# Depthwise convolution in a two-block transformer kernel: six of eight channel chunks on TensorE, two on VectorE

## The chip, the cores and the metric

The kernel runs on one core of one Trainium2 chip. The metric is the device time of one execution in microseconds (us); lower is better.

## What is computed

The kernel computes two transformer blocks for 256 tokens of width 1024 (stick-breaking and latent attention, a product-key expert layer, a differential attention with Fourier groups, two gated feed-forward layers). The change touches only the convolution module of the second block, which stands between those two feed-forward layers:

```python
def conformer_conv(h, pw1_w, pw1_b, dw_w, dw_b, ln_g, ln_b, pw2_w, pw2_b):
    a, g = jnp.split(h @ pw1_w + pw1_b, 2, axis=-1)
    u = a * jax.nn.sigmoid(g)
    u = depthwise_conv(u, dw_w) + dw_b          # 31 taps along the tokens, one filter per channel
    u = jax.nn.silu(layernorm(u, ln_g, ln_b))
    return u @ pw2_w + pw2_b
```

All is float32. The 1024 channels lie in 8 chunks of 128 partitions, the 256 tokens in the free dimension.

## The kernel before

Every engine has one instruction stream, written out by hand, and the streams meet at semaphores; there is no planner, the order is that of the program. Weights come as 128x1024 tiles into a ring of four slots. A weight tile is split into a high part (`split_high`, ScalarE, L554) and a low part (`split_low`, L563, on GpSimd for most kinds of tile and on VectorE for the others), and TensorE multiplies high by high, high by low and low by high (L830, and L890 with L893). A tile's high part may be written only when the tile two before it has been used. Four PSUM banks `psr` rotate through a fixed list of groups (`plan_groups`); four more, `acc`, are used by hand.

**The feed-forward layer before the convolution** (`ffn(0)`) runs 22 steps of tiles `a`, `b` and `d`: three steps are written out (f = 0 to 2), sixteen lie in a loop, three are written out again (f = 19 to 21). GpSimd makes the low parts of `a` and `b`. In the written-out steps from f = 2 it also does work for the convolution: at f = 2 it clears the padded input `up` (L2686) and calls `diagonal(1)`, at f = 19, 20 and 21 `diagonal(3)`. `diagonal(n)` (L2668) makes n pieces of the diagonal weight matrices, one GpSimd product of 128x512 each (L2671); a chunk on TensorE needs two pieces, so that five chunks need ten. These calls stand in GpSimd's stream ahead of the low parts of the next step. TensorE waits for all pieces once, before the convolution module begins.

**The convolution module.** `PE_CONV` (L61) names the chunks whose depthwise convolution TensorE does: 3 to 7. The others, 0 to 2, are done by VectorE. `conv_order` (L145) sets the order of TensorE's and ScalarE's work:

pw1 0 to 5, rep 3, pw1 6, rep 4, pw1 7, conv 3, rep 5, conv 4, rep 6, conv 5, rep 7, conv 6, conv 7, mean.

- `pw1 c`: the two products (value and gate) of one chunk, two weight tiles. ScalarE takes the sigmoid of the gate (L1897), VectorE multiplies it in and writes chunk c of `upad` (`gate(c)`, last statement L2552, which reads PSUM and one SBUF tensor).
- `rep c` (`replicas`, L1318): 16 matmuls with four 32-column groups make shifted copies of a gated chunk in the four `acc` banks, and ScalarE copies them to SBUF (L1905). `rep` has two halves, so that ScalarE copies for chunk c only when conv c-2 is done.
- `conv c` (`packed_conv`, L1331): 8 x 4 matmuls of 32 columns each with the diagonal matrices (L1337) add four taps at a time; ScalarE adds the bias and moves the chunk to `cv` (L1914). The hardware profile counts each float32 matmul as two records, so 16 matmuls are 32 records and 32 are 64.
- VectorE's chunks: one tap is one SCALAR_TENSOR_TENSOR of 128x256 per chunk (L2563) with two SBUF inputs. Tap 0 is a TENSOR_SCALAR (L2574). Taps 1 to 30 run in loops over k, and within one tap over the chunks. Between the loops VectorE does the gates of TensorE's chunks: `taps` (L2577) says after which tap each of them comes.
- `mean` (`mean_of`, L1342): 128x128 products with a matrix of ones sum the eight chunks over channels. They are already in two parts: first those of TensorE's chunks, then, after a wait for `conv_sum`, those of VectorE's chunks. `conv_sum` is raised by an empty instruction behind VectorE's last tap (L2584).

After the mean VectorE centres (L2587), ScalarE squares (L1402), TensorE sums the squares (L777), and the last product `pw2` begins (L818). While TensorE would wait there it runs products of ones (`keep_busy`, L907). ScalarE makes the high parts of two pw2 tiles and loads an activation table between the copy of conv 7 and the first square; GpSimd then makes their low parts.

Of the kernel before, what the change touches and what calls it, by code (L numbers as in the profile page):

```python
# [57 lines left out]
NF = FF // P  # L58
CONV = 31
PADL = CONV // 2  # L60
PE_CONV = (3, 4, 5, 6, 7)  # L61
TAPG = -(-CONV // 4)
REPW = T + 4 * (TAPG - 1)
UPW = REPW + 4
# [81 lines left out]
def conv_order():  # L146

    order = [("pw1", c) for c in range(PE_CONV[0] + 3)]
    for c in PE_CONV[:-1]:
        order += [("rep", c)] + ([("pw1", c + 3)] if c + 3 < KC else [])  # L150
        if c > PE_CONV[0]:
            order.append(("conv", c - 1))
    return order + [("rep", PE_CONV[-1]), ("conv", PE_CONV[-2]), ("conv", PE_CONV[-1]), ("mean", 0)]

# [120 lines left out]
def bank_fills(name):  # L275
# [6 lines left out]
          ("ffn_norm", 8), ("ada_b", 96), ("mix_norm_g", 16), ("ffn_norm_g", 16), ("subln", 1),  # L282
          ("pw1_b", 16), ("dw_w", PE_CONV[0] * CONV), ("dw_p", len(PE_CONV) * TAPG * 4), ("dw_b", 8), ("ln_g", 8), ("ln_b", 8), ("pw2_b", 8),
          ("final_g", 8), ("cc", 16), ("lambdas", 4), ("q_norm", 96), ("k_norm", 96), ("fw", 128)]
# [13 lines left out]
def build(nc, d):  # L298

    with ExitStack() as ctx:  # L300
# [52 lines left out]
        def con(name):  # L353
            return cst[:, co[name][0]:co[name][1]]
# [5 lines left out]
        def cut(spec, base=0):  # L360
            out, at = {}, base
            for name, n in spec:
                out[name] = arena[:, at:at + n]
                at += n
            assert at <= J * T, at
            return out
# [36 lines left out]
        def halves(k, dt=F32, n=16):  # L403
# [38 lines left out]
               for k, last in (("E0", "fs"), ("E1", "fg"))]  # L442
# [7 lines left out]
        a4 = cut([("up", KC * UPW), ("cv", 2048), ("cv2", 2048), ("xc", 2048), ("sig", 512),  # L450
                  ("diag", len(PE_CONV) * TAPG * P), ("rep", 2 * 4 * REPW)], base=c2n + 4096)
        upad = a4["up"].rearrange("p (c n) -> p c n", c=KC)
# [103 lines left out]
        def split_low(eng, n, it=None, per=0):  # L556

            q = split_no(n)
            eng.wait_ge(high_ready, at(it, per, split_no, n) + 1)
            if q >= 2:  # L560
                eng.wait_ge(tile_used, at(it, per, split_no, n) - 1)
            mine = low_by_pool if by_pool(TILES[n]) else low_by_dve
            eng.tensor_tensor(wl[:, q % 2, :], ring[:, n % NS, :], wh[:, q % 2, :], ALU.subtract)\  # L563
                .then_inc(mine, 1)
# [57 lines left out]
        def over_ff(eng, step):  # L622

            for f in range(FF_PEEL):
                step(f)
            with eng.Fori(0, FF_LOOPS) as it:
                for i in range(FF_UNROLL):
                    step(FF_PEEL + i, it)
            for f in range(FF_PEEL + FF_UNROLL * FF_LOOPS, NF):
                step(f)  # L630
# [1306 lines left out]
        def _(dve):  # L1937
# [495 lines left out]
            for c in range(4):  # L2433
                ps = full(dve, ("eo", c))
                for m in range(2):
                    f = 2 * c + m
# [137 lines left out]
                TS(cv[:, c, :], upad[:, c, 0:T], dw[:, c * CONV:c * CONV + 1], par("dw_b")[:, c:c + 1],  # L2574
                   ALU.mult, ALU.add).then_inc(dve_step, 1)
            st.n += len(chunks)
            taps = (1, 1, 3, 5, 8, 12, CONV)  # L2577
            for i, (k0, k1) in enumerate(zip(taps, taps[1:])):
                if k1 > k0:
                    convolve(k0, k1)  # L2580
# [17 lines left out]
            for c in range(4):  # L2598
                ps = full(dve, ("pw2", c))
                for m in range(2):  # L2600
                    f = 2 * c + m
# [21 lines left out]
        def _(pool):  # L2623
# [44 lines left out]
            def diagonal(n):  # L2668
                for _ in range(min(n, len(pieces))):
                    i, k = pieces.pop(0)  # L2670
                    nc.gpsimd.tensor_tensor(  # L2671
                        diag[:, i, k * TAPG // 2:(k + 1) * TAPG // 2, :].rearrange("p k (b n) -> p (k b) n", n=32),
                        con("eye32").unsqueeze(1).broadcast_to([P, half, 32]),
                        dw[:, i, k * half:(k + 1) * half].unsqueeze(2).broadcast_to([P, half, 32]),
                        ALU.mult).then_inc(diagonals, 1)

            def ffn(layer):
                def step(f, it=None):
                    if f < 2 and it is None:
                        return  # L2680
                    for what in ("a", "b"):
                        if (what, layer, f) not in THIRD_UP:
                            split_low(nc.gpsimd, TILE_NO[what, layer, f], it, 3 * FF_UNROLL)
                    if layer == 0 and it is None:
                        if f == 2:
                            nc.gpsimd.memset(a4["up"], 0.0).then_inc(padded, 1)  # L2686
                        diagonal(1 if f == 2 else 3)

                over_ff(pool, step)

# [125 lines left out]
```

## Time and profile before

| | us |
|---|---|
| median of 3 runs (lowest, highest) | 1706.28 (1704.82, 1706.97) |
| the profiled execution, its own time | 1707.69 |
| its span in the trace | 1705.9 |
| TensorE busy | 1665.0 (98%) |
| VectorE busy | 1171.9 (69%) |
| ScalarE busy | 923.1 (54%) |
| GpSimd busy | 756.0 (44%) |
| chain that ended last: TensorE / VectorE / ScalarE | 84% / 7% / 3% |

Times in the trace are counted from the start of the span. A matmul's end is modelled: successive starts say more of TensorE's pace than durations do. In a timeline several like instructions are merged into one row with a count. The granted clock of TensorE is 1.00 in the stretches that are read here, that is, the upper of its two levels (2.4 GHz).

### The profile page before, as it was taken

What the parts mean: (1) busy time and instruction counts of PE and PEld (TensorE: products, weight loads), DVE (VectorE), ACT (ScalarE), POOL (GpSimd) and SP (SyncE); (2) the same over time, 40 slices, a digit from 0 to 9 for tenths busy, and PEclk for the clock granted to TensorE, in tenths of its full rate; (3) what the DMA queues carried; (4) which work ended last, traced back from release to release, by engine and by line L of the source; (5) the groups of instructions that cost most, each with busy time, mean ns of one, the idle gap of its engine ahead of it and who ended that gap; (6) DMA issues with size and microseconds to landing.
All of it is one profiled execution on the core that took longest, in us unless ns stands there. A gap on an engine that the chain in (4) does not pass through costs nothing.

```text
span 1705.9 us, 30984 instructions
## 1 busy us (share of the span) xinstructions
PE 1665.0 (98%) x10672; PEld 1475.2 (86%) x10672; DVE 1171.9 (69%) x2103; ACT 923.1 (54%) x1511; POOL 756.0 (44%) x357
## 2 busy tenths in 40 slices
PE   9999999999999999999999999979999999999998
PEld 8878999988999998888888879948899988789997
DVE  3683369867777777877778876365655579685555
ACT  4463455577666665454455463264555563555554
POOL 3420568888999991000000004303455645235553
PEclk8999999999999999999999999999999999999999
DMA  6312555577555557888888863303555543145553
GB/s 222 99 51 87 171 204 183 183 267 287 168 177 185 173 171 241 289 295 289 289 286 289 287 231 99 99 1 109 168 188 187 181 154 125 51 160 185 184 185 123
DMA packets 86343, 312.39 MB, mean 183 GB/s; under 512 B 9842, under 2 KB 9842, under 8 KB 86130
## 3 DMA queue, kind: packets, MB, share of 16 engines
q1 hardware_dynamic: 85972, 309.38, 53.7%
q0 software_dynamic: 288, 1.97, 0.3%
q8 instruction: 44, 0.72, 0.2%
q14 instruction: 39, 0.32, 0.1%
HBM read 310.26 MB, written 1.05 MB: 182 GB/s over the span
## 4 chain that ended last, share of the span: by engine, by line
PE 84%; DVE 7%; ACT 3%; issue 3%; POOL 1%; DMA 1%; DVEq 0%; SPq 0%; ACTq 0%; POOLq 0%
PE psr L890 17%; PE psr L830 16%; PE psr L1145 10%; PE acc_all L1145 10%; PE psr L893 9%; PE acc_all L830 7%; PE psr L1092 3%; PE psr L1037 2%; DVE arena L2563 1%; DVE wl L563 1%; PE psr L777 1%; POOL wl L563 1%; ACT wh L554 1%; PE psr L928 1%; PE psr L818 1%
## 5 line engine op out<-in xcount | busy, mean ns | idle before, releaser
L563 POOL TENSOR_TENSOR wl<-ring,wh 128x1024 fp32r<-128x1024 f32 x276 | 674.0, 2444 | 569.9 <-ACT wh L554 563.9
L554 ACT ACTIVATE wh<-ring 128x1024 fp32r<-128x1024 f32 x470 | 494.9, 1054 | 300.6 <-PE psr L830 150.7
L890 PE MATMUL psr<-hb,wh 128*128 128x512 f32 x1344 | 343.5, 397 | 0.7 <-DVE hb L1988 0.7
L563 DVE TENSOR_TENSOR wl<-ring,wh 128x1024 fp32r<-128x1024 f32 x194 | 240.4, 1239 | 58.5 <-ACT wh L554 57.5
L890 PEld LDWEIGHTS psr<-hb,wh 128*128 128x128 f32 x1344 | 240.8, 189 | 45.5 <-DVE hb L1988 2.2
L830 PE MATMUL psr<-hb,wh 128*128 128x256 f32 x1584 | 213.2, 287 | 4.9 <-DVE hb L1985 3.1
L830 PEld LDWEIGHTS psr<-hb,wh 128*128 128x128 f32 x1584 | 200.8, 194 | 8.9 <-issue 4.0
L893 PEld LDWEIGHTS psr<-hb,wl 128*128 128x128 f32 x1344 | 182.7, 190 | 15.9 <-DVE wl L563 1.7
L1145 PE MATMUL psr<-wh,hb 128*128 128x512 f32 x504 | 196.1, 389 | 0.0
L1145 PE MATMUL acc_all<-wh,hb 128*128 128x512 f32 x504 | 196.1, 389 | 0.0
L893 PE MATMUL psr<-hb,wl 128*128 128x256 f32 x1344 | 187.7, 282 | 1.0 <-DVE wl L563 0.8
L2656 POOL DMA_DIRECT2D arena<-in_consts x1 | 0.8, 754 | 361.1 <-DVE x L2364 361.1
L1706 ACT ACTIVATE hb<-arena 128x256 fp32r (+1 forms) x126 | 52.6, 418 | 168.0 <-PE acc_all L1145 168.0
L830 PE MATMUL psr<-hb,wl 128*128 128x256 f32 x792 | 112.3, 285 | 0.8 <-POOL wl L563 0.8
L1145 PEld LDWEIGHTS acc_all<-wh,hb 128*128 128x128 f32 x504 | 94.6, 188 | 19.6
L1145 PEld LDWEIGHTS psr<-wh,hb 128*128 128x128 f32 x504 | 94.6, 188 | 19.6
L2208 DVE SCALAR_TENSOR_TENSOR sq<-sq,acc_all 128x1024 f32<-128x1024 f32 x91 | 110.5, 1215 | 0.4
L830 PEld LDWEIGHTS psr<-hb,wl 128*128 128x128 f32 x792 | 102.9, 193 | 1.4 <-POOL wl L563 1.4
L1145 PE MATMUL psr<-wl,hb 128*128 128x512 f32 x252 | 98.0, 389 | 0.0
L1145 PE MATMUL acc_all<-wl,hb 128*128 128x512 f32 x252 | 98.0, 389 | 0.0
L2507 DVE TENSOR_TENSOR fgl<-arena,fgh 128x256 fp32r<-128x256 f32 x40 | 81.4, 2034 | 21.2 <-ACT fgh L1860 21.2
L2274 DVE TENSOR_TENSOR lanes<-psr,lanes 128x256 f32<-128x256 f32 x88 | 37.4, 425 | 73.3 <-ACT lanes L1662 73.1
(381 smaller groups left out, 2743.5 us busy)
## 6 DMA issues: line engine op xcount, KB each, us to landing
ring<-in_peer_u SPq DMA_DIRECT2D x128, 512.0 KB, 3.5
ring<-in_peer_v SPq DMA_DIRECT2D x128, 512.0 KB, 5.0
sq<-in_ada_w SPq DMA_DIRECT2D x91, 512.0 KB, 4.0
ring<-in_ffn_a SPq DMA_DIRECT2D x44, 512.0 KB, 4.0
ring<-in_ffn_b SPq DMA_DIRECT2D x44, 512.0 KB, 3.4
ring<-in_ffn_d SPq DMA_DIRECT2D x44, 512.0 KB, 3.4
ring<-in_pw SPq DMA_DIRECT2D x24, 512.0 KB, 3.5
ring<-in_w_in SPq DMA_DIRECT2D x18, 512.0 KB, 3.9
```

The costliest lines, as they stand in the source:

```text
L554: nc.scalar.activation(wh[:, q % 2, :], ring[:, s, :], ACT.Copy).then_inc(high_ready, 1)
L563: eng.tensor_tensor(wl[:, q % 2, :], ring[:, n % NS, :], wh[:, q % 2, :], ALU.subtract)\
L830: return mm(out, w, a, start=start, stop=stop, skip_group_check=True)
L890: mm(ps[:, :], wh[:, b, chunk(k)], hb[:, k, :, :], start=(k == 0), stop=False, skip_group_check=True)
L893: last = mm(ps[:, 0:T], wl[:, b, chunk(k)], hh[:, k, :], start=False, stop=(k == KC - 1), skip_group_check=True)
L1037: last = mm(ps[:, m * T:(m + 1) * T], w[:, k, m * P:(m + 1) * P], mixed[:, k0 + k, :], start=(k0 + m + k == 0), stop=(k0 + k == 7), skip_g ...
L1092: last = mm(psr[b][:, g * P:(g + 1) * P], oneA[:, i, g, :], oneB[i][:, g, :], start=True, stop=True)
L1145: last = mm(sums[2 * tb + half][:, :], act_part[:, tb * P:(tb + 1) * P], weights[:, w, half * 512:(half + 1) * 512], start=start, stop=sto ...
L1706: A(dst, part, ACT.Copy).then_inc(c_high, 1)
L2208: STT(out=w, in0=w, scalar=1.0, in1=c_rows[0], op0=ALU.mult, op1=ALU.mult, accum_out=ada[:, m, 0:1]).then_inc(ada_used, 1)
L2274: drains(TT(rights[c % 4], psr[GROUP_NO["uw", c] % NB][:, 0:T], rights[c % 4], ALU.add), ("uw", c))
L2507: TT(fgl[:, f % 2, :], fg[:, f % 2, :], fgh[:, f % 2, :], ALU.subtract).then_inc(fg_low, 1)
```

## The change

The constant list of TensorE's chunks gains chunk 2. From it follow: `conv_order` becomes pw1 0 to 4, rep 2, pw1 5, rep 3, pw1 6, conv 2, rep 4, pw1 7, conv 3, rep 5, conv 4, rep 6, conv 5, rep 7, conv 6, conv 7, mean; VectorE convolves chunks 0 and 1 alone; the list of groups has one more (conv 2); the mean's first part has six chunks and its second two; the diagonal matrices are twelve pieces. The list of taps between the gates is rewritten, and the call at f = 2 makes three pieces instead of one. The mean's code itself is not edited.

```diff
-PE_CONV = (3, 4, 5, 6, 7)
+PE_CONV = (2, 3, 4, 5, 6, 7)
@@ VectorE, convolution
-            taps = (1, 1, 3, 5, 8, 12, CONV)
+            taps = (1, 1, 3, 6, 9, 12, 16, CONV)
             for i, (k0, k1) in enumerate(zip(taps, taps[1:])):
                 if k1 > k0:
                     convolve(k0, k1)
                 if i < len(PE_CONV):
                     gate(PE_CONV[i])
@@ GpSimd, ffn(0)
                         if f == 2:
                             nc.gpsimd.memset(a4["up"], 0.0).then_inc(padded, 1)
-                        diagonal(1 if f == 2 else 3)
+                        diagonal(3)
```

## Rows read from the trace of the kernel before

**Rows 1.** Page, engines: busy us, share of span, instructions.

```profile
PE 1665.0 (98%) x10672; PEld 1475.2 (86%) x10672; DVE 1171.9 (69%) x2103; ACT 923.1 (54%) x1511; POOL 756.0 (44%) x357
```

**Rows 2.** Chain of waits at the mean: start us, us, what.

```profile
1466.51 0.88 DVE arena L2563 x2
...
1467.49 1.58 PE psr L1346 x6
...
1469.09 0.70 DVE arena L2587
```

**Rows 3.** Timeline of TensorE: start, us, line, operation, operands, count, idle before.

```profile
1419.03 2.08 PE L830 MATMUL psr<-hb,wh 128*128 128x256 f32 x16
...
1424.87 2.12 PE L1327 MATMUL acc_all<-arena,cst 128*32 128x284 f32 x32
1426.93 2.18 PE L830 MATMUL psr<-hb,wh 128*128 128x256 f32 x16
...
1440.87 3.66 PE L1337 MATMUL psr<-arena 128*32 128x256 f32 x64
1444.35 2.10 PE L1327 MATMUL acc_all<-arena,cst 128*32 128x284 f32 x32
1446.27 3.64 PE L1337 MATMUL psr<-arena 128*32 128x256 f32 x64
1449.72 2.10 PE L1327 MATMUL acc_all<-arena,cst 128*32 128x284 f32 x32
...
1464.03 2.43 PE L1346 MATMUL psr<-arena,ones 128*128 128x256 f32 x10
1467.49 1.56 PE L1346 MATMUL psr<-arena,ones 128*128 128x256 f32 x6 [1.04 <-DVEq L2584]
1468.89 1.50 PE L907 MATMUL acc_all<-ones 128*128 128x128 f32 x12
1470.65 3.69 PE L777 MATMUL psr<-sq,ones 128*128 128x256 f32 x16 [0.26 <-ACT sq L1402]
1474.18 2.17 PE L907 MATMUL acc_all<-ones 128*128 128x128 f32 x18
```

**Rows 4.** Timeline of VectorE in the convolution, same columns.

```profile
1417.52 0.47 DVE L2552 SCALAR_TENSOR_TENSOR arena<-psr,prm,arena 128x256 f32<-128x256 f32 x1
1417.91 8.59 DVE L2563 SCALAR_TENSOR_TENSOR arena<-arena,prm 128x256 f32<-128x256 f32 x6
...
1444.72 22.66 DVE L2563 SCALAR_TENSOR_TENSOR arena<-arena,prm 128x256 f32<-128x256 f32 x57
```

**Rows 5.** Timeline of GpSimd in the same stretch, same columns.

```profile
1412.57 7.38 POOL L563 TENSOR_TENSOR wl<-ring,wh 128x1024 fp32r<-128x1024 f32 x3 [2.49 <-ACT wh L554]
1420.42 2.46 POOL L563 TENSOR_TENSOR wl<-ring,wh 128x1024 fp32r<-128x1024 f32 x1 [0.48 <-ACT wh L554]
```

**Rows 6.** Timeline of ScalarE at the end of the convolution, same columns.

```profile
1450.51 1.78 ACT L1905 ACTIVATE arena<-acc_all 128x284 f32<-128x284 f32 x4
...
1464.53 1.99 ACT L554 ACTIVATE wh<-ring 128x1024 fp32r<-128x1024 f32 x2
1466.54 1.28 ACT L1424 ACT_TABLE_LOAD   x1
```

**Rows 7.** Timeline of GpSimd in the first feed-forward layer, steps 2 and 19.

```profile
1213.44 1.05 POOL L2671 TENSOR_TENSOR arena<-cst,prm 128x512 f32<-128x512 f32 x1
1215.16 2.67 POOL L563 TENSOR_TENSOR wl<-ring,wh 128x1024 fp32r<-128x1024 f32 x1 [0.67 <-ACT wh L554]
...
1355.86 4.06 POOL L2671 TENSOR_TENSOR arena<-cst,prm 128x512 f32<-128x512 f32 x3
1359.88 4.96 POOL L563 TENSOR_TENSOR wl<-ring,wh 128x1024 fp32r<-128x1024 f32 x2
```

**Rows 8.** Timeline of TensorE there: low products of `a`, steps 3 and 20.

```profile
1218.53 1.12 PE L893 MATMUL psr<-hb,wl 128*128 128x256 f32 x8
...
1362.53 1.22 PE L893 MATMUL psr<-hb,wl 128*128 128x256 f32 x8
```

## Prediction

> **What bounds the kernel now.** I read the engines first [rows 1]: TensorE is busy 98% of the span, so work added to it must be assumed to cost its full length, and only time in which it truly waits can be won back. Next the chain of waits at the place that changes [rows 2]: the chain runs through VectorE's taps and reaches TensorE only at 1467.49. Read alone, this says that VectorE's convolution sets the end of the stage, and that taking a third of its taps away must help. The timeline of TensorE says how much it can help [rows 3]. TensorE works without a gap from 1419.03 to 1464.03, does the first part of the mean, waits 1.04 us for VectorE, and finishes the mean at 1468.89, where the next thing begins. Two engines are nearly balanced here, and VectorE is late by only about a microsecond. So the question is whether TensorE gets more than that back for one more chunk.
>
> Is TensorE at its peak, or only painted busy? A full-width mean or norm record comes every (1474.18 - 1470.65) / 16 = 0.221 us, a 32-column record of the convolution every (1444.35 - 1440.87) / 64 = 0.054 us [rows 3]. The ratio of four is what four column groups at work side by side give, so the convolution's matmuls are paced by the array, not by a hidden wait.
>
> **TensorE, the added chunk.** Between two convolutions one `rep` takes 1446.27 - 1444.35 = 1.92 us and one `conv` 1449.72 - 1446.27 = 3.45 us [rows 3]. The chunk costs 5.37 us. In addition one more pair of pw1 tiles now follows a `rep`: behind a rep such a pair takes 1432.87 - 1426.93 = 5.94 us (the second rep of the stage starts at 1432.87, as the pattern repeats), without one 1424.87 - 1419.03 = 5.84 us, so 0.10 us more, and the first 32-column product behind full-width ones costs 3.48 instead of 3.45 us [rows 3]. Sum +5.5 us, all on TensorE's path: the end of conv 7 moves from 1464.03 to 1469.5.
>
> The rows so show that a change between full-width and 32-column work costs something near 0.1 us. The Trainium skill (TensorEngine Tiling (Array Packing), Key Properties) says that a change of tiling mode drains TensorE, which speaks against this order, since it adds two such changes. It gives no figure; without that effect this term would be 5.4, with it 5.5.
>
> **TensorE, the mean.** Before, the mean takes 1468.89 - 1464.03 = 4.86 us with the wait inside [rows 3]. After, all 16 records follow each other if VectorE is done, like the 16 of the norm: 3.53 us [rows 3]. That gives back 1.3 us. The first part waits for ScalarE's copies, as it did, and has more records ahead of the last copy.
>
> **VectorE, the removed chunk.** It loses 30 taps and one tap 0. Undisturbed, a tap comes every 22.66 / 57 = 0.398 us [rows 4], so 12 us leave VectorE. None of them counts beyond the 1.3 us above. Its new end: TensorE finishes pw1 7 at 1419.03 + 2.06 + 5.94 + 2.06 + 5.94 + 3.48 + 1.92 + 5.94 = 1446.4, then come sigmoid and gate (1 us), then 30 taps (12 us): about 1459.5, some 13 us ahead of its part of the mean. The cover is thick. One more loop of taps costs nothing that the path sees.
>
> **VectorE's gates.** Each `rep` and the bank of each later group wait for a gate, and gates queue behind taps. While GpSimd makes low parts, taps crawl: six taps took 8.59 us [rows 4], because a tap that starts under a GpSimd product of 2.4 us ends with it [rows 5]. The tightest one is gate 3, now behind four taps. Tap 0 and gate 2 stand behind one GpSimd product at most and are done soon after its end, 1412.57 + 7.38 / 3 = 1415.0; then the taps get one start per GpSimd product and one in each gap between products, so the fourth ends in the gap before 1420.42 or with the product after it, at 1422.9 [rows 5], and gate 3 by 1423.4. TensorE asks for it at rep 3, at 1419.03 + 2.06 + 5.94 = 1427.0. Cost nothing, cover 3.6 us. Gates 4 to 7 have more room.
>
> **ScalarE.** It gets four copies and one bias more, 1.78 + 0.47 = 2.3 us in 5.37 us of TensorE's time [rows 6], hidden. Behind conv 7 it makes two high parts and loads a table, ending at 1467.82 before [rows 6] and at 1473.3 after; the first square can start at about 1474.0, since before it started at 1469.88 and the mean moves by 4.2. So 0.7 us of cover remain. If high parts ran slower than that, the rest would be on the path. GpSimd's low parts for pw2 move along with them.
>
> **GpSimd, two more pieces at f = 2.** They stand ahead of the low part of tile `a` of step 3. Before, the one piece took 1.05 us, and the low part (1215.16 to 1217.83) came 0.7 us ahead of its product at 1218.53 [rows 7, 8]. After, three pieces follow each other. In the last steps three pieces take 4.06 us, more than 3 x 1.05, and the low parts after them 2.48 us each; TensorE's low product then starts 0.17 us behind the end of the first of these low parts [rows 7, 8]. Put at f = 2: 1213.44 + 4.06 + 2.48 + 0.17 = 1220.15, so TensorE waits 1.6 us. With pieces of 1.05 us and no collision it is 0.7 us. Nothing gives this back: the steps behind it have TensorE as their bound, and a later wait of GpSimd for ScalarE moves along. A gain is excluded, since the pieces add work ahead of a product that waits. I take 1.6, the row with the same three pieces. The collision is that VectorE makes the low part of tile `d` in between. The Trainium skill (SBUF — State Buffer, Who interferes with whom) has the rule: a VectorE instruction with two SBUF inputs and a GpSimd instruction that reads SBUF exclude each other, and the first keeps the other out for its whole length. By that rule this term is 1.6, without it 0.7; the triple of rows 7 agrees with it.
>
> **Nothing else.** The diagonal matrices grow by 1024 columns, so that the second half of `rep` lies over the memory of the first products' inputs; their readers are done long before rep 3, and no wait is added. The banks rotate by one. The load at the start grows by one column of parameters.
>
> **Sum.** +5.5 - 1.3 + 1.6 = +5.8 us. The profiled execution took 1707.69 us, 1.4 above the median of the three runs; against it the changed kernel would take 1713.5, against the median of 1706.28 it takes 1712.1. This is +0.34%.
>
> **The rivals.**
>
> A, the forecast: both costs come as worked out, 1711 to 1713.
>
> B, the pieces at f = 2 are cheap: only the 0.7 us case, or less, if the two engines interleave well. Then +4.2 to +4.9, 1710.5 to 1711.2. For it speaks that only one VectorE product lies in that stretch; against it the triple in the last steps. 15%.
>
> C, a new wait: gate 3 is late behind locked taps. The four taps would have to take two GpSimd products more than I count, 2 x 2.5 us, putting gate 3 at about 1428.3 plus its 0.5; TensorE then waits 1.8 us at rep 3, 1713.9. It decides from the point where gate 3 ends after 1427.0. The skill's rule on the shared port named above is the one that would do this. Or ScalarE's table load passes its cover. 14% together.
>
> D, not slower: VectorE's chain is the bound, as the chain of waits says, and TensorE's 5.5 us fit into slack that the modelled ends of matmuls hide. Place: from rep 3 to the mean. Then only the removed wait shows, -1.3, and +1.6 if the pieces cost: 1705.0 to 1706.6. It would decide if TensorE's steady period for a chunk stayed 5.37 us while the stage's length stayed 45 us. For it speaks only the chain; against it the pace of four per full-width record and the gapless row of starts. 8%.
>
> E, something with no row here, on either side. 3%.
>
> That the change doesn't do what it says can't well be: the list drives both engines, and one piece more or less would stop the kernel rather than slow it.
>
> **From this the numbers.** A has 60%. "Slower by over 0.2%" means above 1709.7, about the least that a measurement of this kernel can tell from no change. Nearly all of A and C (0.72) and two thirds of B with a bit of E (0.11): slower 0.83. D and the lowest part of B: within 0.2%, 0.14. Faster by over 0.2% would need -3.4 us, and no case reaches it: 0.03. The range reaches from below B (1710.5 with the pieces at nothing, less 1.2 us, since the three runs before spread over 2.2 us) to above C: 1709.3 to 1714.5. D is left out.
>
> **What would show it right or wrong.** Right: TensorE gapless from rep 2 to the end of the mean; 45.0 us from the start of pw1 5 (before) against 50.5 us from the start of rep 2 to the end of conv 7; the mean in 3.5 us with no wait for VectorE, whose last tap is over by about 1460; three pieces of some 4 us in step 2 of the first feed-forward layer, and a wait of 1.6 us of TensorE for GpSimd in step 3. Wrong: a stage from pw1 5 to the mean that isn't longer; a wait of TensorE at a `rep`; VectorE's taps ending after 1465; no wait at step 3.

## The result, and the profile of the changed kernel

The changed kernel takes 1714.45 us, median of 5 runs (1712.51 to 1716.07), against 1706.28 us of the kernel before, also 5 runs (1704.82 to 1707.71). The ratio is 1.0045, 95% interval [1.0034, 1.0056]. It is slower by 8.2 us, where 5.8 us were forecast. The profiled execution took 1716.07 us, its span is 1714.3 us against 1705.9 us.

The page, engines, answers to [rows 1]: TensorE has 6.5 us and 96 records more, VectorE 10.0 us less.

```profile
PE 1671.5 (98%) x10768; PEld 1476.5 (86%) x10768; DVE 1161.9 (68%) x2072; ACT 925.4 (54%) x1516; POOL 757.3 (44%) x359
```

The chain of waits at the mean answers to [rows 2] (start us, us, what). The taps are gone from it, the mean is one piece.

```profile
1464.28 6.91 PE psr L1337 x128
1471.19 3.67 PE psr L1346 x16
1474.88 0.70 DVE arena L2587
```

The timeline of TensorE in the same stage answers to [rows 3] (start, us, line, operation, operands, count, idle before). From 1420.51 to 1474.67 no row has an idle time.

```profile
1420.51 2.12 PE L1327 MATMUL acc_all<-arena,cst 128*32 128x284 f32 x32
1422.56 2.18 PE L830 MATMUL psr<-hb,wh 128*128 128x256 f32 x16
...
1436.51 3.66 PE L1337 MATMUL psr<-arena 128*32 128x256 f32 x64
...
1464.09 7.10 PE L1337 MATMUL psr<-arena 128*32 128x256 f32 x128
1471.12 3.72 PE L1346 MATMUL psr<-arena,ones 128*128 128x256 f32 x16
1474.67 1.50 PE L907 MATMUL acc_all<-ones 128*128 128x128 f32 x12
```

VectorE, same columns, answers to [rows 4]. Its last tap ends at 1461.1, then it stands idle for 13.74 us.

```profile
1414.48 7.71 DVE L2563 SCALAR_TENSOR_TENSOR arena<-arena,prm 128x256 f32<-128x256 f32 x4
1422.12 0.47 DVE L2552 SCALAR_TENSOR_TENSOR arena<-psr,prm,arena 128x256 f32<-128x256 f32 x1
...
1449.06 12.08 DVE L2563 SCALAR_TENSOR_TENSOR arena<-arena,prm 128x256 f32<-128x256 f32 x30
1474.88 2.48 DVE L2587 SCALAR_TENSOR_TENSOR arena<-psr,arena 128x512 f32<-128x512 f32 x4 [13.74 <-PE psr L1346]
```

GpSimd and TensorE in steps 2 and 3 of the first feed-forward layer, same columns, answer to [rows 7, 8]: three pieces ahead of the low parts, and a wait of TensorE that the kernel before doesn't have.

```profile
1213.30 4.05 POOL L2671 TENSOR_TENSOR arena<-cst,prm 128x512 f32<-128x512 f32 x3
1217.31 4.91 POOL L563 TENSOR_TENSOR wl<-ring,wh 128x1024 fp32r<-128x1024 f32 x2
```

```profile
1219.91 1.21 PE L893 MATMUL psr<-hb,wl 128*128 128x256 f32 x8 [1.36 <-POOL wl L563]
```

**Where the time is.** I cut the span at starts of instructions that both kernels have. S1 runs from the first L893 of step 2 (1212.23 before, 1212.08 after) to the first record of `keep_busy` behind the mean; S2 from there to the first record (L791) of the next layer's norm, which lies behind the product pw2; S3 from ScalarE's root (L1435) in the very last norm to the end of the span, which is 1705.874 us before and 1714.272 us after. Between S2 and S3 lie 196.27 us before and 196.26 us after.

| us | before | after | difference |
|---|---|---|---|
| to the start of S1 | 1212.23 | 1212.08 | -0.15 |
| S1: step 2 to the end of the mean | 256.66 | 262.59 | +5.93 |
| S2: the norm and pw2 | 33.88 | 35.50 | +1.62 |
| between | 196.27 | 196.26 | -0.01 |
| S3: the last 7 us | 6.83 | 7.84 | +1.01 |
| span | 1705.9 | 1714.3 | +8.4 |

S1, the stretch that the forecast is about, has what it said. The other 2.6 us lie behind the mean, in two places whose instructions the change doesn't touch.

**S2.** ScalarE's timeline behind the mean, after (same columns): it waits 1.94 us for a weight tile of pw2 to land.

```profile
1495.43 1.06 ACT L554 ACTIVATE wh<-ring 128x1024 fp32r<-128x1024 f32 x1 [1.94 <-DMA ring<-in_pw]
```

Before, the same tile let it wait 0.26 us:

```profile
1487.96 1.06 ACT L554 ACTIVATE wh<-ring 128x1024 fp32r<-128x1024 f32 x1 [0.26 <-DMA ring<-in_pw]
```

TensorE, after, waits for that tile's high and low part, where before it had no gap in pw2 until the norm:

```profile
1496.63 2.15 PE L830 MATMUL psr<-hb,wh 128*128 128x256 f32 x16 [0.69 <-ACT wh L554]
1499.02 1.22 PE L830 MATMUL psr<-hb,wl 128*128 128x256 f32 x8 [0.24 <-POOL wl L563]
...
1510.17 1.10 PE L791 MATMUL psr<-sq,ones 128*128 128x256 f32 x4 [1.29 <-ACT wh L554]
```

The late low part lies under VectorE's addition, too. In both kernels this addition ends 0.55 us behind the end of GpSimd's product (1498.97 after, 1491.51 before). Before, only the last 0.2 us of that product were left when the addition began; after, 1.9 us were. VectorE, after:

```profile
1497.08 2.43 DVE L2607 TENSOR_TENSOR x<-x,arena 128x512 f32<-128x512 f32 x1
```

and before:

```profile
1491.31 0.76 DVE L2607 TENSOR_TENSOR x<-x,arena 128x512 f32<-128x512 f32 x1
```

What is new at the tile's transfer? SyncE asks for four tiles at 1490.2 (1484.4 before). The view of the DMA queues in the 7 us around these requests, after, has a line that the one of before (1484.2 to 1491.2) lacks, a packet of instructions on queue q8, and a longer median to landing (last number, us):

```profile
q1 hardware_dynamic: 548, 2.02, 80.6%
q8 instruction: 1, 0.02, 1.1%
ring<-in_pw SPq DMA_DIRECT2D x4, 512.0 KB, 6.5
```

Before:

```profile
q1 hardware_dynamic: 569, 2.09, 82.6%
ring<-in_pw SPq DMA_DIRECT2D x4, 512.0 KB, 4.8
```

Narrower windows put this packet (16 KB) at 1493.0 after, 2.8 us behind the first request. Before, such packets come at 1481.5 and 1498.05, with 128 TensorE records between them, so the nearest one is 3.0 us ahead of the requests. The packet's 1.1% of 16 engines over 7 us is 1.2 us of one DMA engine. I take these packets for TensorE's code, since they come by its records, not by time: between those at 1439.7, 1447.3, 1454.9 and 1461.4 in the convolution lie 120 to 136 records. A kernel with 96 more records has its packets elsewhere.

The end of each tile's transfer can be seen as well. It is marked by 16 packets of 4 bytes, as many as there are DMA engines; the view counts them as "under 512 B". Before, the first tile has its 16 between 1487.2 and 1487.7:

```profile
DMA packets 69, 0.22 MB, mean 434 GB/s; under 512 B 16, under 2 KB 16, under 8 KB 69
```

After, 15 come between 1493.1 and 1493.7, and the sixteenth between 1494.9 and 1495.0:

```profile
DMA packets 72, 0.23 MB, mean 389 GB/s; under 512 B 15, under 2 KB 15, under 8 KB 72
DMA packets 12, 0.05 MB, mean 451 GB/s; under 512 B 1, under 2 KB 1, under 8 KB 12
```

Read as one marker for each engine, one engine of 16 is late, by 1.3 us, about the length of the instruction packet, and the tile counts as landed only at 1495.4, 5.2 us after its request instead of 3.5.

**S3.** The DMA queues in the last 7 us, after; in the same stretch of the kernel before there is no second line.

```profile
q1 hardware_dynamic: 576, 1.05, 40.5%
q14 instruction: 1, 0.01, 0.3%
```

That packet (8 KB) comes at 1712.5, 1.75 us before the end. The waits of SyncE in the same 7 us (engine, line, releaser: us in all, times, longest) say where the microsecond lies: in its last wait, for the output's transfers. After:

```profile
SPq L300 <- DMA out<-sq: 2.9, 1, 2.9
```

Before:

```profile
SPq L300 <- DMA out<-sq: 1.9, 1, 1.9
```

The last of the four output transfers lands 3.2 us after its request, before 2.2 us. Of its 16 markers 15 are there by 1712.35; the sixteenth comes at 1712.83, right where the instruction packet, 0.31 us long, ends. Window 1712.4 to 1712.9:

```profile
q14 instruction: 1, 0.01, 3.9%
q1 hardware_dynamic: 2, 0.00, 1.4%
```

Whether the two packets are causes, runs have to show.

### The profile page after: what moved, and what is told of

Same layout as the page of the kernel before. It is cut to its first block, busy times and chain, and to the rows that moved or that the text cites. A ratio compares the mean times of both kernels' runs of the same rounds, so it can differ in the third digit from the quotient of the medians.

```text
span 1714.3 us, 31088 instructions
## 1 busy us (share of the span) xinstructions
PE 1671.5 (98%) x10768; PEld 1476.5 (86%) x10768; DVE 1161.9 (68%) x2072; ACT 925.4 (54%) x1516; POOL 757.3 (44%) x359
## 3 DMA queue, kind: packets, MB, share of 16 engines
HBM read 310.26 MB, written 1.05 MB: 182 GB/s over the span
## 4 chain that ended last, share of the span: by engine, by line
PE 87%; DVE 5%; ACT 3%; POOL 2%; issue 2%; DMA 1%; SPq 0%; DVEq 0%; POOLq 0%; ACTq 0%
PE psr L890 17%; PE psr L830 17%; PE psr L1145 10%; PE acc_all L1145 10%; PE psr L893 9%; PE acc_all L830 7%; PE psr L1092 3%; PE psr L1037 2%; POOL wl L563 1%; PE psr L1337 1%; PE psr L777 1%; ACT wh L554 1%; DVE wl L563 1%; PE psr L928 1%; PE psr L818 1%
## 5 line engine op out<-in xcount | busy, mean ns | idle before, releaser
L893 PEld LDWEIGHTS psr<-hb,wl 128*128 128x128 f32 x1344 | 182.7, 190 | 17.6 <-POOL wl L563 3.0
L893 PE MATMUL psr<-hb,wl 128*128 128x256 f32 x1344 | 187.7, 282 | 2.3 <-POOL wl L563 1.5
```

The costliest lines, as they stand in the source:

```text
L893: last = mm(ps[:, 0:T], wl[:, b, chunk(k)], hh[:, k, :], start=False, stop=(k == KC - 1), skip_group_check=True)
```

## The experiments

Each time is the median, with its ratio to the kernel before run beside it. The part ahead of S1 differs by several microseconds between executions, 1208.9 to 1214.2 at the start of S1, in kernels that don't differ there; so the whole time hides effects of one or two microseconds, and the stretches decide on them. Each stretch is read from one profiled execution; where no edit bears on a stretch it comes again within 0.1 us, S2 within 0.3 as long as no tile is late.

| kernel | S1 | S2 | S3 | time, before beside it | ratio [95%] |
|---|---|---|---|---|---|
| before | 256.66 | 33.88 | 6.83 | 1706.28 | |
| after | 262.59 | 35.50 | 7.84 | 1714.45, 1706.28 | 1.0045 [1.0034, 1.0056] |
| after_again | 262.61 | 34.68 | 7.83 | 1715.13, 1707.11 | 1.0051 [1.0038, 1.0065] |
| pieces_early | 257.72 | 34.13 | 6.83 | 1708.50, 1707.11 | 1.0007 [0.9998, 1.0016] |
| pieces_late | 261.91 | 35.42 | 7.84 | 1714.20, 1707.11 | 1.0047 [1.0033, 1.0060] |
| taps_kept | 262.65 | 35.40 | 6.85 | 1715.40, 1707.11 | 1.0054 [1.0040, 1.0067] |
| taps_left_out | 255.38 | 34.03 | 6.83 | 1706.37, 1706.16 | 1.0003 [0.9993, 1.0014] |
| four_four | 270.78 | 34.01 | 6.81 | 1721.85, 1706.16 | 1.0093 [1.0076, 1.0109] |
| request_two | 262.58 | 35.42 | 7.84 | 1716.69, 1706.16 | 1.0056 [1.0042, 1.0070] |
| loop_before | 255.05 | 33.91 | 6.83 | 1705.75, 1706.16 | 0.9995 [0.9986, 1.0005] |
| shift_after | 262.59 | 33.94 | 7.84 | 1714.74, 1706.55 | 1.0045 [1.0032, 1.0058] |
| shift_before | 256.70 | 33.97 | 6.85 | 1720.39, 1706.55 | 1.0079 [1.0065, 1.0093] |
| loop_shift_after | 259.67 | 33.88 | 7.84 | 1712.14, 1706.55 | 1.0029 [1.0020, 1.0037] |
| longer_code | 262.59 | 35.41 | 6.86 | 1713.95, 1706.58 | 1.0041 [1.0026, 1.0055] |

**after_again: the changed kernel once more, unedited.**

> The changed kernel once more, unedited, as the control of this set. Theory 1 (the whole loss is in the stage up to the mean): +5.8 us against the kernel before, with the profile ending some 5.8 us later, and the 1.7 us that the first look showed behind the mean (ScalarE waiting 1.9 us for a pw2 tile) and the 1.0 us at the last store gone or differing, since they are chance of the DMA. Theory 2 (the changed kernel also loses behind the mean): +8.2 us again, with a wait of ScalarE for the pw2 tile of nearly 2 us again.

S1 comes again to 0.02 us. S2 has +0.80 us over before instead of +1.62, with a wait for the tile of 1.14 us and the packet at 1492.9, 1.2 us behind the first request (1491.6). The sixteenth marker of the tile is 0.7 us late here. S3 is longer again. So the costs behind the mean belong to the kernel, and the one in S2 varies from 0.8 to 1.6 us.

**pieces_early: the kernel before with the changed call at f = 2 alone.**

```diff
-                        diagonal(1 if f == 2 else 3)
+                        diagonal(3)
```

> The kernel before, with three diagonal pieces at f = 2 of the first feed-forward layer instead of one, and so one instead of three at f = 21 (the ten pieces are the same). Theory 1: TensorE waits 1.4 to 1.6 us for GpSimd's low part in step 3 and gets nothing back, since the last pieces at f = 21 are followed by idle time of GpSimd: +1.5 us. Rival (B of the prediction): the wait is shorter or is given back before the convolution: +0 to +0.7 us.

S1 is 1.06 us longer. TensorE in step 3 shows the same wait as the changed kernel:

```profile
1218.71 1.22 PE L893 MATMUL psr<-hb,wl 128*128 128x256 f32 x8 [1.37 <-POOL wl L563]
```

The product starts 1.5 us later, and its first two records lie 0.1 us further apart, 1.65 us in all; 0.6 of it comes back at the layer's end, because ten pieces made early leave only one at f = 21, and TensorE's wait for VectorE at its last products falls from 0.91 to 0.31 us. The changed kernel needs twelve and has no such return (0.90 us there).

**pieces_late: the changed kernel with its two additional pieces behind the layer instead.**

```diff
-                        diagonal(3)
+                        diagonal(1 if f == 2 else 3)
@@ behind the layer
             ffn(0)
+            diagonal(2)
```

> The changed kernel, with one diagonal piece at f = 2 as before and the two others behind the last low part of the layer, where GpSimd is idle for 20 us. Theory 1: 1.5 us less than the changed kernel, that is +4.2 us against the kernel before up to the mean. Rival: no difference to the changed kernel, or a new wait of TensorE for the last pieces at the beginning of the convolution module.

The wait in step 3 is gone, yet S1 falls by only 0.7 us, not by the 1.5. The five pieces that now follow each other took 7.23 us, from 1370.61 on, and VectorE's last small operations lie beside them (VectorE, same columns):

```profile
1375.67 1.26 DVE L2507 TENSOR_TENSOR fgl<-arena,fgh 128x256 fp32r<-128x256 f32 x1
1376.86 1.02 DVE L2031 TENSOR_TENSOR raw_h<-ada,raw_h 128x8 fp32r<-128x8 f32 x1
```

In the changed kernel they take 0.41 and 0.17 us. TensorE waits 1.76 us for the first of them, and after that wait the clock that it is granted falls. A view by stretches (from:to, us, then busy us and records of PE, PEld, DVE, ACT and POOL, granted clock, DMA share, GB/s):

```profile
1371.00:1378.10 7.10, 5.34 (x43) 5.08 (x42) 6.64 (x7) 4.42 (x7) 6.84 (x5) 1.00 0.69 216
1378.10:1383.00 4.90, 4.90 (x26) 4.79 (x26) 4.21 (x11) 4.08 (x8) 0.00 (x0) 0.65 0.08 30
```

The 0.65 is a mean over both levels of the clock. So the place of the pieces does decide the step 3 term, but a second place has its own price, for the same reason. The Trainium skill (SBUF — State Buffer, Who interferes with whom) has the rule that a VectorE instruction with two SBUF inputs and a GpSimd instruction that reads SBUF keep each other out for a whole instruction; the trace agrees here, 1.26 us instead of 0.41, and at L2607 above, 2.43 us instead of 0.76, with most of the product still ahead.

**taps_kept: the changed kernel, but VectorE still does all its 90 taps.** TensorE has its six chunks; VectorE convolves chunk 2 as well, with the taps of another chunk and into a spare place, and that result is not used.

```diff
-            chunks = range(PE_CONV[0])
+            chunks = range(3)
-            taps = (1, 1, 3, 6, 9, 12, 16, CONV)
+            taps = (1, 1, 3, 5, 8, 12, CONV)
-                if i < len(PE_CONV):
-                    gate(PE_CONV[i])
+                if i < len(PE_CONV) - 1:
+                    gate(PE_CONV[i + 1])
```

> The changed kernel, in which VectorE still does all 30 taps of a third chunk, into a spare place with the weights of chunk 0; nothing reads that result. So TensorE has the sixth chunk and VectorE is not relieved. Theory 1 (the relief of VectorE brings nothing once TensorE has the chunk): VectorE's last tap ends at about 1469 to 1471, before TensorE has finished the first part of the mean at about 1473.8, so the time is that of the changed kernel within 0.5 us. Rival (VectorE sets the stage's end): 1 to 4 us more than the changed kernel, with a wait in the mean.

VectorE, same columns: the last 57 taps end at 1471.0, 10 us later than in the changed kernel and still in time.

```profile
1448.34 22.65 DVE L2566 SCALAR_TENSOR_TENSOR arena<-arena,prm 128x256 f32<-128x256 f32 x57
1474.16 2.48 DVE L2590 SCALAR_TENSOR_TENSOR arena<-psr,arena 128x512 f32<-128x512 f32 x4 [3.17 <-PE psr L1346]
```

S1 is 262.65 us, as with 60 taps (262.59). Once TensorE has six chunks, the 12 us taken off VectorE are worth nothing. Nothing of S1's growth depends on VectorE's share of the taps.

**taps_left_out: the kernel before without the 30 taps of one of VectorE's chunks.** The other half of the exchange alone.

```diff
-                n = len(chunks)
+                n = 2
...
-                    for i, c in enumerate(chunks):
+                    for i, c in enumerate(chunks[:2]):
```

> The kernel before, in which VectorE leaves out the 30 taps of chunk 2 behind tap 0 (so this chunk of the convolution is not computed in full). It shows what relieving VectorE is worth alone. Theory 1: only the wait in the mean goes; the stage up to the end of the mean gets 1.3 us shorter, from 1464.0 on TensorE does 16 records in 3.5 us, and the time is 1.3 us less than before. Rival (VectorE's chain sets the stage): the stage gets shorter by up to the 12 us that leave VectorE.

The mean is one row, from 1461.73 to 1465.29, 3.56 us:

```profile
1461.73 3.72 PE L1346 MATMUL psr<-arena,ones 128*128 128x256 f32 x16
1465.29 1.50 PE L907 MATMUL acc_all<-ones 128*128 128x128 f32 x12
```

S1 loses 1.28 us, the forecast's 1.3. Taking a third of VectorE's convolution away for nothing at all gives 1.3 us in the stage, and 1.0003 [0.9993, 1.0014] in the whole time, no difference that can be told.

**four_four: one chunk the other way, four on TensorE and four on VectorE.**

```diff
-PE_CONV = (3, 4, 5, 6, 7)
+PE_CONV = (4, 5, 6, 7)
...
-            taps = (1, 1, 3, 5, 8, 12, CONV)
+            taps = (1, 2, 4, 6, 9, CONV)
```

> The opposite move: chunks 4 to 7 on TensorE and 0 to 3 on VectorE, eight diagonal pieces (1, 3, 3, 1). Theory 1 (balance at five and three): TensorE is done 5.5 us earlier, VectorE 12 us later, its last tap at about 1479, so that the second part of the mean waits some 19 us and the time is 12 to 13 us above the kernel before. Rival D (TensorE's added work fitted into slack, VectorE no bound): about 5.5 us less than before or no difference.

S1 is 14.1 us longer. TensorE waits 19.74 us for VectorE's taps (TensorE, same columns):

```profile
1457.77 2.00 PE L1346 MATMUL psr<-arena,ones 128*128 128x256 f32 x8
1479.50 3.78 PE L1346 MATMUL psr<-arena,ones 128*128 128x256 f32 x8 [19.74 <-DVEq L2584]
1483.07 1.91 PE L907 MATMUL acc_all<-ones 128*128 128x128 f32 x12
```

Part of the length is the clock. By stretches, the wait and the mean's second part:

```profile
1459.76:1479.50 19.74, 0.00 (x2) 0.00 (x1) 19.62 (x50) 1.78 (x2) 19.74 (x1) 0.59 0.00 0
1479.50:1483.07 3.57, 3.57 (x8) 2.86 (x9) 0.00 (x0) 0.00 (x0) 3.57 (x2) 0.50 0.00 0
```

After the long wait eight records take 3.57 us, 0.446 us each at a granted clock of 0.50, which is the lower of the two levels (1.2 GHz); with 1.00 they take 0.221 us each. So S1 has 12.3 us of balance and 1.8 us of clock. Of the three splits that were run, five and three is the best: one chunk to TensorE costs 4.6 to 5.9 us of S1 (4.6 with the pieces in the loop, see below), one to VectorE 14.1.

**request_two: the changed kernel, with the last pw2 tiles asked for later,** so that fewer transfers share the queues with the tile that is late. The first theory for S2 was crowding among the tiles.

```diff
+                if name == ("pw2", 6):
+                    sp.wait_ge(tile_ready[(n - 2) % NS], 16 * ((n - 2) // NS + 1))
```

> The changed kernel, with one wait added on SyncE: pw2 tiles 6 and 7 are requested only when tile 4 has landed, so that two tiles share the DMA engines at first and not four. Theory 2a (the loss behind the mean is the first pw2 tile landing late among four): tile 4 lands about 3.5 us after its request, ScalarE's wait for it falls from 1.1 to 1.9 us to under 0.5, and the time is 1 to 1.7 us below the changed kernel. Rival (the late landing comes from something ahead of all four): the wait stays.

ScalarE still waits 1.88 us for the tile, which lands 5.1 us after its request, and S2 stays at 35.42 us. This theory falls. The packet on q8, here 2.9 us behind the first request, was left as the suspect.

**shift_after: the changed kernel with 32 more TensorE records at its start,** 16 products of two columns, so that the code packets fall elsewhere.

```diff
             keep_busy(18)
+            for _ in range(16):
+                mm(acc[3][:, 0:2], ones, ones[:, 0:2], start=True, stop=True)
```

> The changed kernel with 16 two-column products of ones (32 records, 64 instructions) added on TensorE in the wait at its start, results unused. Theory 3 (the loss behind the mean is an instruction packet of 16 KB that falls among the first pw2 tiles): the sixth chunk's 96 records moved TensorE's later blocks of instructions by 96 of 128 records, that is 32 records later, so that a packet that lay 3 us ahead of the tile requests now lies 1 to 2 us behind them. 32 more records move it back: no packet within 6 us behind the requests, ScalarE's wait for the tile 0.3 to 0.6 us instead of 1.1 to 1.9, the stretch from the end of the mean to the next norm about 34.0 us instead of 34.7 to 35.5. Rival (something else in the changed kernel makes the tile late): wait and stretch stay.

S2 is 33.94 us, what it was before the change. The packet now comes at 1487.4, 2.4 us ahead of the requests (1489.7), and the tile is in time: a wait of 0.39 us, and the median to landing is 4.9 us. The DMA queues around the requests have no second line any more:

```profile
q1 hardware_dynamic: 513, 1.90, 71.7%
ring<-in_pw SPq DMA_DIRECT2D x4, 512.0 KB, 4.9
```

Nothing near the convolution was edited. So the place of the packet decides over S2; loop_shift_after below, with the packet 3.0 us ahead and S2 at 33.88 us, says the same. The whole time doesn't fall. The 32 records move the first weight product from 14.91 to 16.82 us, but S1 starts at 1211.59, inside the spread of the other kernels, so whether this takes back what S2 gives isn't shown.

**shift_before: the mirror, the kernel before with 96 more records,** as many as the change adds.

```diff
             keep_busy(18)
+            for _ in range(48):
+                mm(acc[3][:, 0:2], ones, ones[:, 0:2], start=True, stop=True)
```

> The mirror: the kernel before with 48 such products (96 records, as many as the sixth chunk has) at the start, some 0.8 us more than the wait there covers. Theory 3: the packet falls 1 to 2 us behind the requests of pw2 tiles 4 to 7, ScalarE waits 1.1 to 1.9 us instead of 0.3 to 0.6, and the stretch from the end of the mean to the next norm grows from 34.0 to 34.7 to 35.5 us. Rival: wait and stretch stay as in the kernel before.

The packet comes at 1503.4, 3.2 us behind the first request at 1500.2, later than in any profile with a late first tile (1.2 to 2.9 us). All 16 markers of the first tile come by 3.2 us after its request; the second tile has one that is 1.4 us late:

```profile
1503.87 1.06 ACT L554 ACTIVATE wh<-ring 128x1024 fp32r<-128x1024 f32 x1 [0.42 <-DMA ring<-in_pw]
1506.59 1.06 ACT L554 ACTIVATE wh<-ring 128x1024 fp32r<-128x1024 f32 x1 [1.67 <-DMA ring<-in_pw]
```

That one has cover, and S2 is 33.97 us: the longer S2 that was expected didn't come. A packet behind the requests again goes with a late tile; whether the late tile costs anything depends on which one it is. The 13.8 us that this kernel loses are at its start: the 96 records take from 12.77 to 30.67 us, where the kernel before begins with the first weight product at 14.78. TensorE never idles there, but the granted clock, 1.00 at first, falls to 0.50 at 15.4 us and stays there until 35.9. It falls in the kernel before, too (at 15.7 us, behind a wait of 1.87 us), but there, with full-width products, it is back at 1.00 by 22.5 us. The mean over the first half:

```profile
12.77:22.00 9.23, 9.23 (x58) 9.23 (x56) 7.73 (x15) 2.52 (x4) 2.40 (x1) 0.64 0.35 110
```

**longer_code: the changed kernel with 24 more VectorE instructions at its start,** for S3: if the q14 packet is VectorE's code, more code ahead moves it.

```diff
             V.memset(ones, 1.0).then_inc(ones_made, 1)
+            for _ in range(24):
+                st.do(V.memset(small[:, 63:64], 0.0))
```

> The changed kernel with 24 one-column memsets of a spare column on VectorE at its very start, where VectorE waits for the input. Theory 4 (the last 1.0 us of the loss is a packet of VectorE's instructions that is fetched 2 us before the end, because the change shortened VectorE's code by a few instructions and so moved the last block's border): the packet falls earlier than 7 us before the end, and the stretch from the root of the last norm to the end of the span is 6.8 to 6.9 us as in the kernel before, not 7.8 to 7.9. Rival (the stores at the end are slower for another reason): the stretch stays at 7.8 to 7.9 us.

S3 is 6.86 us, the length of before (6.83), and no instruction packet is left in the last 7 us; the last one on q14 comes 17.9 us before the end, and SyncE's last wait is 1.9 us again. S2 stays at 35.41, as TensorE's code is the same. In all fourteen profiles the packet at the end and the longer S3 go together: both with the new list of taps on VectorE (after, after_again, pieces_late, request_two, shift_after, loop_shift_after), neither with the old one or with longer_code. The whole time, 1.0041 [1.0026, 1.0055], can't tell this microsecond.

**loop_before: the kernel before with its ten pieces made mostly in the layer's loop,** two in each pass, one at f = 2 and one at f = 19, where GpSimd has idle time.

```diff
-                        diagonal(1 if f == 2 else 3)
+                    if layer == 0 and it is not None and f - FF_PEEL < 2:
+                        piece(lambda w: bass.ds(it * (2 * w) + (f - FF_PEEL) * w, w))
+                    if layer == 0 and it is None and f in (2, 19):
+                        n = 8 + (2, 19).index(f)
+                        piece(lambda w: slice(n * w, (n + 1) * w))
```

> The kernel before, with eight of the ten diagonal pieces moved into the loop of the first feed-forward layer (two per pass of four steps), one at f = 2 and one at f = 19. In the loop GpSimd is idle 3.3 us per step. Theory 1: the pieces are free there; the waits of TensorE for GpSimd's low parts at f = 20 and 21 (0.3 and 0.6 us) and part of the one for VectorE at the last down product (0.9 us) go: 0.9 to 1.6 us less than before. Rival: a piece in the loop delays VectorE's or GpSimd's low parts and costs TensorE a wait in each pass, up to 1 us each.

S1 is 1.61 us shorter than before. TensorE's waits for GpSimd in the last steps are gone and the one for VectorE behind them is 0.31 us instead of 0.91, 1.2 us together. The other 0.4 us come in the convolution: the wait in the mean falls from 1.04 to 0.20 us, while a later low part in pw1 7 costs 0.45. In the whole time it is 0.9995 [0.9986, 1.0005], the lowest of all kernels here and still no difference that can be told.

**loop_shift_after: the changed kernel with its twelve pieces in the loop and the 32 records of shift_after.** It frees the exchange from the pieces' cost and from S2's.

```diff
+                    if layer == 0 and it is not None and f - FF_PEEL < 3:
+                        piece(lambda w: bass.ds(it * (3 * w) + (f - FF_PEEL) * w, w))
...
             keep_busy(18)
+            for _ in range(16):
+                mm(acc[3][:, 0:2], ones, ones[:, 0:2], start=True, stop=True)
```

> The changed kernel freed of both side costs: its twelve diagonal pieces in the loop of the first feed-forward layer (three per pass of four steps), and the 16 small products of the run before. What is left is the exchange itself. Theory 1: no wait of TensorE at step 3, first feed-forward layer shorter by 1.5 us for step 3 and 1.6 us for its end, as in the kernel before with its pieces in the loop; TensorE's stage still 5.5 us longer and the mean 1.3 us shorter (only 0.5 shorter against that kernel, where VectorE was late by 0.2 us): about 2.6 us above the kernel before, 4.2 to 5 above the one with its pieces in the loop. So six chunks lose even at their best. Rival (the exchange is neutral, the loss was the side costs): within 1 us of the kernel before with its pieces in the loop.

S1 is 259.67 us, 3.01 more than before and 4.62 more than loop_before, which has the same pieces in the same manner. So with the pieces out of the way the exchange of a chunk still loses 4.6 us. Against the kernel before, which waits longer in its mean, it is 5.6 - 1.3 = 4.3.

## Why the prediction was right, and what it missed

The sign and the mechanism in the convolution and in step 3 were right, the sum was 2.4 us short. That 1714.45 still lies within the stated range, by 0.05 us, is luck: it is above the 1711 to 1713 of the forecast's own case, the range reached up there for rival C, a late gate, and what filled it were two costs that the prediction did not have. after_again, with 8.0 us more than the kernel before run beside it, is as far above the forecast difference. By its own steps:

**TensorE, the added chunk: right.** Forecast 5.5 us; the stage from the start of rep 2 to the end of conv 7 is 1471.12 - 1420.51 = 50.6 us against 50.5, without a gap, so the term is 5.6. The 0.1 us more are in rep 4 with pw1 7, 1447.96 - 1439.99 = 7.97 against 1.92 + 5.94 = 7.86. taps_kept shows that this is so whatever VectorE does. Rival D, that VectorE's chain is the bound and TensorE's rows hide slack, is out by taps_kept, and by taps_left_out, which gives the 1.3 us and no more.

**The mean: right.** 1474.67 - 1471.12 = 3.55 us against 3.53, no wait; the return is 1.31 us, and 1.28 in taps_left_out.

**Two more pieces at f = 2: right.** 4.05 us for three (4.06 forecast), a wait of 1.36 us, and the low product of step 3 starts 1.5 us later counted from the start of step 2's (7.83 us after it, against 6.30 before); forecast 1.6. With the first two records 0.1 us further apart the step costs 1.65, and 5.6 - 1.3 + 1.65 is S1's +5.93. The row with the same three pieces was the one to take, rival B's 0.7 wasn't. "Nothing gives this back" was right only as the piece count stood: pieces_early gave 0.6 back. The Trainium skill (SBUF — State Buffer, Who interferes with whom) has the rule of mutual exclusion that the prediction named; the trace agrees: two of the pieces took 1.05 us each and the one that started under VectorE's low part 2.03, until 0.9 us after that low part's end.

**VectorE's and ScalarE's covers: right.** Step 3 puts the after trace 1.5 us later, so the forecast's instants are read with 1.5 added. Last tap: 1459.5 forecast, 1461.1 measured, 1459.6 without the shift. Gate 3: by 1423.4 forecast, ended at 1422.6 with the shift in it, where TensorE asks at 1428.5. ScalarE's table load kept 0.75 us of cover against 0.7 forecast; rival C did not come about. (Its price was counted too high: the fourth tap at 1422.9 plus two products of 2.5 us and 0.5 for the gate is 1428.4, a wait of 1.4 us and not 1.8.) This row of ScalarE shows what is left between its load's end at 1474.9 and VectorE's first result:

```profile
1473.62 1.28 ACT L1424 ACT_TABLE_LOAD   x1
1475.66 2.36 ACT L1402 ACTIVATE sq<-arena 128x512 f32<-128x512 f32 x4 [0.75 <-DVE arena L2587]
```

**"Nothing else": this is the step that failed.** It looked at banks, memory and the parameters' load, and took what comes behind the mean to be the same as before, only later. S1's forecast of +5.8 met +5.93, but 0.8 to 1.6 us came in S2 and 1.0 us in S3. Both come from the length of the code, not from what it computes. TensorE's 96 more records move its 16 KB packet from 3 us ahead of four tile requests to 1.2 to 2.9 us behind them, and a tile with little cover lands late; shift_after moved the packet ahead and took the whole cost away. VectorE's rewritten taps put an 8 KB packet into the last microseconds; longer_code moved it and took the cost away. The Trainium skill (Runtime: NRT & Kernel Launch, Instruction fetch mechanics) has code fetched in blocks of 16 KiB with a cost that is "mostly hidden". The block is what the trace shows for TensorE; the packets on q14, which I take for VectorE's, have 8 KB. In the convolution four of TensorE's fall without a gap of TensorE, so there they are hidden; at these two places they aren't, with 0.8 to 1.6 and 1.0 us. With the size and order of the packets in the trace of before, the S2 term could have been asked for, as a rival of its own.

Added up with the spread of S2, 5.9 + (0.8 to 1.6) + 1.0 is 7.7 to 8.5 us; the medians differ by 8.2 and, in after_again, by 8.0.

**How a packet holds a transfer up, and what stays open.** For S2 the markers show it. In the six profiles whose 16 KB packet begins 1.2 to 2.9 us behind the first request (after, after_again, pieces_late, taps_kept, request_two, longer_code), 15 of the first tile's 16 markers come in time and the sixteenth 0.7 to 1.5 us late; in shift_before this happens to the second tile, and in the seven others to neither. The packet takes 1.0 to 1.3 us in these six. So one DMA engine is busy with the packet, and a tile has landed only when the last engine's share has. Why the delay is 0.7 us in one profile and 1.3 to 1.5 in the others isn't shown.

For S3 the same is seen for half of the microsecond: the last marker of the output comes 0.5 us later, right behind the 8 KB packet. From this marker to the landing 1.05 us pass instead of 0.53, and this other half is open. That the packets are the cause rests on moving them and on these markers; in all these runs the edit that moved a packet also added instructions far away, at the start. That q8 carries TensorE's code and q14 VectorE's is inferred from what moved them.

## What to carry to other kernels

When one engine is busy 98% and another waits for it nearly everywhere, as here, what taking work off the other can win is the wait that ends there, here 1.04 us (1.3 with what goes with it), however much of the chain of waits runs through the other engine; what giving the work to the first costs is read from its successive starts, here 5.5 us. Work added to the code of an engine also moves the packets in which its instructions are fetched: look in the DMA view for instruction packets near transfers with little cover and near the end, and allow for them; here they cost 0.8 to 1.6 and 1.0 us. Compare stretches between instructions that both kernels have, since the whole time can't tell effects of this size.

## What the hardware showed that was not expected

- Instruction packets share the stage with the weight tiles: with one of 16 KB 1.2 to 2.9 us behind the first of the requests, one of the 16 packets that mark the tile's end was 0.7 to 1.5 us late and ScalarE's wait for the tile 1.1 to 1.9 us instead of 0.3 to 0.6; in the changed kernel's profile the median to landing was 6.5 us instead of 4.8.
- One packet of 8 KB 1.75 us before the end goes with an end that is 1.0 us later, in six profiles of six, and in none of the eight without it.
- A wait of 1.76 us of TensorE was followed by a granted clock of 0.65, a mean of both levels, over the next 4.9 us; the usual wait of 0.90 us at the same place was not (1.00 in the changed kernel from 1380.70 to 1385.00). After 19.74 us it was 0.50.
- Products of two columns, one behind the other without a gap, did not bring the clock back: it stood at 0.50 from 15.4 us on while they ran until 30.67, where the kernel before, with full-width products, was back at 1.00 by 22.5 us. They are no means to keep TensorE at its upper level.
